# Four modulation sums moved from the first layer's output projection to its third merge

### What is the reference?

```
for l in range(DEPTH):                                   # DEPTH = 2
    mod = silu(c) @ w_mod[l] + b_mod[l]                  # context tokens: silu(c_ctx)
    shift, scale, gate = split(mod, 3)                   # 1024 channels each
    h = x * (1 + scale) + shift
    proj = h @ w_in[l]                                   # branch inputs, paths, merge gates
    y_hy, y_da, y_mla = hyena(...), diff_attention(...), mla_attention(...)
    br = stack([y_hy, y_da, y_mla]) * silu(paths)
    merged = sum_i sigmoid(merge_i) * (br_i @ w_branch[l, i])
    x = layer_norm(ALPHA * x + gate * (merged @ w_out[l]))
```

### What was edited?

The lists of how many sums follow each step change for the first layer, and with them `EARLY` from 15 to 19. Sums 15 to 18 follow merge steps instead of projection steps. Five sums are left in the output projection: two after the first step, two after the second, one after the third. Their loads on SyncE's queue are renumbered to match.

```diff
-MOD_PATH, MOD_MERGE, MOD_OUT = ((0, 1, 1, 1), (0, 0, 1, 1)), ((2, 1, 2, 1, 2, 1, 2, 1), (1,) * 6 + (0, 0)), ((2, 2, 2, 1, 1, 1) + (0,) * 6, (0,) * 12)
+MOD_PATH, MOD_MERGE, MOD_OUT = ((0, 1, 1, 1), (0, 0, 1, 1)), ((2,) * KD, (1,) * 6 + (0, 0)), ((2, 2, 1) + (0,) * 9, (0,) * 12)
...
-                        upto = (0, 0, 4, 4, 6, 8, 9, 9)
+                        upto = (0, 0, 4, 4, 5, 5, 5, 5)
                         for n in range(EARLY[l] + upto[i - 1], EARLY[l] + upto[i]):
                             at_, users = mod_user(l, n)
                             if at_:
                                 sp.wait_ge(*mod_done(*users[at_ - 1]))
                             sp.dma_start(modw[mod_buffer(l, n)], A["w_mod_rows"][len(MODS[0]) * l + n])\
                               .then_inc(mod_here[mod_buffer(l, n)], 16)
```

### Where does the old version spend its time?

The page is one execution under the profiler, slowest core; times in us unless marked ns, Lnnn a source line. Parts: engine busy times, 40 slices in busy tenths (PEclk is TensorE's granted clock), DMA queues, the critical chain, the costliest instruction groups (busy, mean ns, idle before and its releaser), DMA issues.

```text
span 1823.8 us, 28616 instructions
## 1 busy us (share of the span) xinstructions
PE 1762.1 (97%) x11632; PEld 1579.5 (87%) x11632; DVE 1135.8 (62%) x1626; ACT 694.6 (38%) x1189; POOL 485.1 (27%) x234
## 2 busy tenths in 40 slices
PE   7999999999999999999889999999999999999997
PEld 5687799878898888999877969998888898889997
DVE  5699895455364544576978989935543544445655
ACT  4424312444344555322263332224432455552223
POOL 0100033221242222477300000432222421225663
PEclk9999999999999999999999999999999999999999
DMA  8211122111211111354621112211121111114531
GB/s 311 79 58 35 36 93 76 55 50 56 70 36 54 39 54 58 125 199 132 242 93 35 50 43 70 82 58 55 45 68 60 51 51 42 42 53 151 177 111 70
DMA packets 51124, 149.03 MB, mean 82 GB/s; under 512 B 9707, under 2 KB 13931, under 8 KB 50353
## 3 DMA queue, kind: packets, MB, share of 16 engines
q1 hardware_dynamic: 47394, 133.05, 22.0%
q10 hardware_dynamic: 3600, 14.16, 2.2%
HBM read 140.59 MB, written 6.59 MB: 81 GB/s over the span
## 4 chain that ended last, share of the span: by engine, by line
PE 76%; DVE 14%; issue 4%; POOL 2%; DMA 2%; ACT 1%; SPq 0%; DVEq 0%; POOLq 0%; ACTq 0%
PE PS L913 10%; PE PS L908 10%; PE PS L909 10%; PE PS L928 7%; PE PS L934 7%; PE PS L929 6%; PE PS L1029 5%; PE PS L1018 4%; PE PS L1042 4%; PE PS L1225 2%; PE PS L1060 2%; PE PS L1063 2%; POOL Wl L2185 1%; DVE Wl L1733 1%; DVE work L1706 1%
## 5 line engine op out<-in xcount | busy, mean ns | idle before, releaser
L2185 POOL TENSOR_TENSOR Wl<-W,Wh 128x1024 fp32r<-128x1024 f32 (+3 forms) x176 | 371.6, 2112 | 1177.7 <-ACT Wh L1349 1177.7
L908 PE MATMUL PS<-Hh,Wh 128*128 128x320 f32 x1472 | 436.6, 311 | 5.8 <-DVE work L1882 3.3
L909 PE MATMUL PS<-Hl,Wh 128*128 128x320 f32 x1472 | 433.1, 309 | 0.0
L1712 DVE TENSOR_REDUCE st<-PS 128x1 f32<-128x640 f32 (+1 forms) x160 | 114.8, 718 | 287.8 <-PE PS L1042 184.8
L908 PEld LDWEIGHTS PS<-Hh,Wh 128*128 128x128 f32 x1472 | 276.3, 188 | 20.1 <-issue 20.1
L909 PEld LDWEIGHTS PS<-Hl,Wh 128*128 128x128 f32 x1472 | 276.4, 188 | 0.0
L1349 ACT ACTIVATE work<-PS 128x640 f32<-128x640 f32 (+8 forms) x276 | 170.9, 627 | 263.2 <-PE PS L913 85.8
L913 PE MATMUL PS<-Hh,Wl 128*128 128x320 f32 x1472 | 231.0, 309 | 1.6 <-POOL Wl L2185 1.6
L913 PEld LDWEIGHTS PS<-Hh,Wl 128*128 128x128 f32 x1472 | 219.6, 188 | 2.1 <-POOL Wl L2185 2.1
L1349 ACT ACTIVATE Wh<-W 128x1024 fp32r<-128x1024 f32 (+3 forms) x208 | 186.9, 899 | 76.8 <-PE PS L913 50.5
L928 PE MATMUL PS<-Hh,Wh 128*128 128x320 f32 x544 | 168.8, 324 | 1.9 <-ACT Wh L1349 0.8
(11 more groups left out here) (283 smaller groups left out, 3145.3 us busy)
## 6 DMA issues: line engine op xcount, KB each, us to landing
W<-in_w_in SPq DMA_DIRECT2D x132, 512.0 KB, 3.5
W<-in_w_branch SPq DMA_DIRECT2D x48, 256.0 KB, 2.7
work<-in_w_mod_rows ACTq DMA_DIRECT2D x23, 512.0 KB, 4.6
W<-in_w_out SPq DMA_DIRECT2D x16, 512.0 KB, 4.6
pmod_w<-in_w_mod SPq DMA_DIRECT2D x5, 1024.0 KB, 12.5
late_modulation_w<-in_w_mod_rows SPq DMA_DIRECT2D x5, 512.0 KB, 6.6
x_mid<-work SPq DMA_DIRECT2D x1, 2560.0 KB, 8.5
work<-x_mid SPq DMA_DIRECT2D x1, 2560.0 KB
```

Of the source, the lines that this page charges most:

```text
L908: pe.matmul(out, Wh[:, b, kk, :], xh[:, kk, t], start=kk == 0, stop=False)
L909: pe.matmul(out, Wh[:, b, kk, :], xl[:, kk, t], start=False, stop=False)
L1712: return dve.tensor_reduce(out, two(ps) if n > CTX else ps[:, 0:n], mybir.AxisListType.XY if n > CTX else AX, ALU.max, negate=True)
L2185: return pool.tensor_tensor(out, in_, high.bitcast(f32), ALU.subtract)
```

### How long did it take before?

| | |
|---|---|
| time, median of 3 runs | 1824.56 us (1821.17 to 1824.86) |
| profiled execution: time, span | 1825.6 us, 1823.8 us |
| TensorE busy | 1762.1 us, 97% |
| VectorE busy | 1135.8 us, 62% |
| ScalarE busy | 694.6 us, 38% |
| GpSimd busy | 485.1 us, 27% |
| sums of L1798 in the merge form (`raw<-work`), 46 passes | 83.9 us, 1823 ns mean |

### What happened to the run time?

New time over old: 1.0013, so close to no change.

The changed kernel takes 1826.76 us (median of 20 runs, 1823.94 to 1829.45) against 1824.12 us for the kernel before (20 runs, 1821.17 to 1826.43): ratio 1.0013, 95% interval 1.0007 to 1.0019. It is slower by about 2.6 us (1.3 to 3.5 us by the interval), where about 5 us faster was forecast.

The account below looks back on a forecast made before the run. The prediction took TensorE to pace the merge and VectorE to be short from 867.6 to 931.5 us, in the output projection. Stops of 2.3 us plus about 3 us gave 5 us off: 1819.5 us, range 1815 to 1824.

Parts of the forecast that it names:

- fits the gap they have now: Third branch's merge: four steps gain a second sum, about 3.5 us each, within VectorE's present waits at 10.56 us a step.
- The bias addition in the third step and contention with GpSimd: Merge: full steps pass 10.56 us by 1.2 us in five steps; output projection 6 us late, 1830 us; slower 0.07.
- Four sums fewer behind the merge take 5 us off: Output projection: four of nine late sums leave, net 12 us less VectorE work; 5 us off the layer's end.
- 2.3 us of two stops of TensorE: Output projection: TensorE stops 1.37 us behind the filter network's arguments and 0.90 us behind a weight copy on ScalarE.
- an estimate of about 3 us for the merged additions: Output projection's end: about 3 us estimated from the last merged additions, which come at VectorE's pace.
- A later end of VectorE's merge work stops nothing: Merge's end about 3.3 us later, first late sum from 867.6 to about 871 us; TensorE is inside the second column.

### Why was the prediction wrong?

**The main cause.** A sum is two passes of VectorE, and in each merge step GpSimd makes three subtractions (the low parts of the merged activations and of two weight tiles). Two sums in every step make a chain of four passes and three subtractions, which take turns: in the changed kernel the first passes of the first three steps start at 785.90, 796.66 and 807.44 us, 10.77 us apart, where TensorE needs 10.56 us for a step. Every step then ends 0.21 us later, until the fourth pass comes after the start of GpSimd's third subtraction and takes 3.3 us instead of 1.23 (in the changed kernel in the third step, 813.55 against 813.49 us); from there VectorE sets the pace at 11.6 us a step. That costs 4.97 us up to the output projection's first transposes, and only 3.39 us come back behind them. Shown by easing the turns: with the merged activations' low part made by VectorE, 0.8 us more work a step, GpSimd had two subtractions left and they ran behind the passes; all steps held 10.56 us, every pass took 1.23 us, and the kernel with the four moved sums took 1819.13 us, while the same move in the kernel before left it at 1823.89 us. Whether one subtraction less or the new place of the other two did it was not separated.

**A second sum of about 3.5 us "fits the gap they have now": the step that failed.** The gap was read from single rows: 1.06 us of idle VectorE after a two-sum step, and steps 10.56 us apart. But in the kernel before every two-sum step was followed by a one-sum step, which wiped out what it left behind. Its trace shows that at the second operation of the first three steps, with two, one and two sums; the second of them comes after a two-sum step:

```profile
782.37 0.82 DVE L1979 TENSOR_TENSOR MG<-MG,th 128x640 f32<-128x640 f32 x1
...
792.93 1.03 DVE L1979 TENSOR_TENSOR MG<-MG,th 128x640 f32<-128x640 f32 x1
...
803.49 0.83 DVE L1979 TENSOR_TENSOR MG<-MG,th 128x640 f32<-128x640 f32 x1
```

With two-sum steps in a row and the bias addition out of the way, this addition took 0.82, 1.03, 1.24 and 1.45 us, 0.21 us more each time, and then the steps locked. Both numbers stood in the trace before: the fourth pass of a two-sum step started 0.45 us ahead of the third subtraction (789.78 against 790.23 us), and at 0.21 us a step that lasts for three steps. Putting one sum less into the fourth step alone brought the merge back to 10.56 us a step (1823.2 us in all).

**"The bias addition in the third step and contention with GpSimd" push the steps past 10.56 us, 1830 us: the mechanism that came true.** It was named as a way to a time slower by over 0.2%, which had a chance of 0.07. The measured ratio of 1.0013 lies within 0.2%, which had 0.33, and the time 2.8 us above the stated range. Its size for the merge was near, 6 us against 4.97 us up to the transposes; what it left out is the 3.39 us that come back behind them. Its cause was half right: the contention is, the bias addition is not needed. With it moved behind the merge the lock came one step later and the kernel took 1824.94 us, still with 11.6 us steps. One pass done twice in the first step alone, in that same kernel, locked all steps behind it (1829.37 us).

**Four sums fewer behind the merge take 5 us off: right in size, when the merge ends on time.** The forecast added 2.3 us of two stops of TensorE and an estimate of about 3 us for the merged additions. With the low part on VectorE the stretch from the first transposes to the next layer's first tile took 57.17 us against 62.20 us, 5.03 us less. TensorE's stops of 1.37 us, of 0.90 us (two of them) and of 2.42 us behind a merged addition were down to one of 1.4 us, beside two of about 4.7 and 0.6 us that stay in every kernel. In the changed kernel the stretch was only 3.39 us shorter; a new stop of 1.57 us behind output weights that were loaded late is nearly the whole of the 1.64 us between the two.

**A later end of VectorE's merge work stops nothing: right with a delay of under 4 us, wrong with more.** The forecast moved the first late sum by about 3.3 us. Counted from the first merge step it came 3.7 us later with the low part on VectorE, and 9.8 us later in the changed kernel. The output weights queue behind the late loads, which wait for the last early sum. That sum ended 7.6 us ahead of TensorE's first transposes in the kernel before and 3.6 us ahead with the low part on VectorE, and no weight was late. It ended 2.6 us ahead with one sum less in the fourth step, and TensorE stopped 1.08 us for a weight. In the changed kernel, with the bias addition moved, and with that and a pass doubled it ended 2.4 us ahead, and the stops were 1.57, 1.04 and 0.97 us. That this delay is the only reason why one sum less in the fourth step brought back just 0.63 us was not tested: it also kept a sixth late sum.

### What carries over to other kernels?

A step that fits by 1 us when a lighter step follows it need not fit when it is repeated: look for what it hands to the next step (here 0.21 us in one VectorE row), multiply by the number of steps, and compare with the margin by which an operation wins its turn (here 0.45 us). Where two engines take turns, their operations add up; compare the sum with the pace of the engine that should set it, not one engine's busy time. Easing the turns can be worth more than VectorE time: 0.8 us more VectorE work a step turned a loss of 2.6 us into a gain of 5.0 us.

### What did the runs show of the hardware?

A VectorE operation whose turn it is not shows no wait in the profile; it shows as a longer duration. The bias addition of 128x16 elements took 1.15 us in the changed kernel and 2.26 us in the kernel before, in both ending with the GpSimd subtraction that ran beside it, and 0.17 us where none ran. A pass that starts inside a subtraction ends about 1.1 us after it: 828.62 against 827.54 us. GpSimd waits in turn: its weight subtraction of 128x1024 took 2.42 us or 3.05 to 3.47 us in the same merge, longer by 0.21 us whenever the pass it met was that much later. The first operation of a step, which reads one input from PSUM, took 0.81 to 0.82 us in all eight steps of this merge in every kernel, whatever GpSimd did. One input from SBUF is no protection, though: the conversion behind it (L1982, one input, 128x640) took 0.49 us alone and, in the kernel with the low part on VectorE, 1.47 us in three steps and 2.57 us in the last one, where a GpSimd subtraction ran beside it.

The Trainium skill, "SBUF — State Buffer", section "SBUF: two separate sides", says that VectorE and GpSimd share one pair of ports as an exclusive lock, that a VectorE operation with two SBUF inputs takes it only against a GpSimd operation that reads SBUF, and that the loser fully blocks until the other's whole instruction is over. The traces agree: a pass has two SBUF inputs and waits for the end of the subtraction (3.31 us), while the operation with a PSUM input did not wait in any step (0.82 us).
